# A hybrid decoder layer on eight cores: loads held back to set points, and one block's transposes spread

**Profile.** The page is one execution under the profiler, slowest core; times in us unless marked ns, Lnnn a source line. Parts: engine busy times, 40 slices in busy tenths (PEclk is TensorE's granted clock), DMA queues, the critical chain, the costliest instruction groups (busy, mean ns, idle before and its releaser), DMA issues.

```text
span 2053.8 us, 34093 instructions; the slowest of 8 cores (2042.5 to 2053.8 us)
## 1 busy us (share of the span) xinstructions
PE 1919.5 (93%) x9942; PEld 898.2 (44%) x10080; DVE 878.7 (43%) x1789; ACT 1036.9 (50%) x2076; POOL 658.4 (32%) x967
## 2 busy tenths in 40 slices
PE   1789999879999999999988999999999999999998
PEld 1455555434334444443444444444444444444443
DVE  3566777674333545567666523122121313131121
ACT  4555756559999999887785212121211212121111
POOL 2455666442222424355334423030302111020202
PEclk9999999989999999999999999999999999999999
DMA  9766864351001323333437764040211313040101
GB/s 297 238 138 128 202 168 133 113 158 56 34 13 57 91 57 106 88 101 113 132 113 155 185 150 148 1 134 11 90 54 62 82 45 100 11 134 11 62 6 47
DMA packets 112395, 206.52 MB, mean 101 GB/s; under 512 B 59096, under 2 KB 62168, under 8 KB 107992
## 3 DMA queue, kind: packets, MB, share of 16 engines
q1 hardware_dynamic: 108472, 178.65, 27.9%
q0 software_dynamic: 3744, 25.69, 7.8%
HBM read 166.55 MB, written 48.76 MB: 105 GB/s over the span
## 4 chain that ended last, share of the span: by engine, by line
PE 82%; DMA 5%; SPq 3%; issue 3%; ACT 3%; DVE 2%; POOL 1%; POOLq 0%; DVEq 0%; ACTq 0%
PE bank L611 81%; SPq L581 3%; ACT PT L587 1%; PE bank L618 1%; DMA w1f<-w 1%; DMA Wd<-wd 1%; DMA wstage<-wout 1%; DMA yg_scr<-yn 1%; DMA Wu<-wu 1%; DVE PT L590 0%; SPq L584 0%; DMA ckTb<-ck_scr 0%; DMA kpb<-kp_scr 0%; ACT Np L587 0%; POOL bag L590 0%
## 5 line engine op out<-in xcount | busy, mean ns | idle before, releaser
L587 ACT ACTIVATE PT<-bank 128x512 bf16<-128x512 f32 (+1 forms) x1088 | 555.2, 587 | 53.1 <-PE bank L611 48.9
L611 PE MATMUL bank<-Q,KT 96*128 96x512 bf16 (+3 forms) x1152 | 402.3, 364 | 5.7 <-ACT PT L587 2.9
L611 PE MATMUL bank<-PT,V 128*128 128x512 bf16 (+3 forms) x1114 | 381.1, 361 | 16.9 <-DVE PT L590 7.6
L611 PE MATMUL bank<-h2T,Wg 128*128 128x512 bf16 x1408 | 333.5, 379 | 2.5 <-DVE bag L1292 1.5
L587 ACT ACTIVATE sgt<-bank 128x512 bf16<-128x512 f32 x176 | 104.9, 596 | 457.1 <-PE bank L611 438.6
L611 PE MATMUL bank<-h2T,Wu 128*128 128x512 bf16 x1408 | 332.1, 379 | 2.4 <-DVE mixt L598 1.4
L611 PE MATMUL bank<-Wd,h1T 128*128 128x512 bf16 x1376 | 303.0, 379 | 5.5 <-DMA Wd<-wd 3.8
L590 DVE TENSOR_TENSOR h1T<-bank,sgt 128x512 bf16<-128x512 f32 x176 | 121.5, 691 | 379.5 <-PE bank L611 365.1
L611 PE MATMUL bank<-W,hT 128*128 128x512 bf16 (+2 forms) x1263 | 258.9, 358 | 20.1 <-ACT W L587 7.3
L611 PEld LDWEIGHTS bank<-Wd,h1T 128*128 128x128 bf16 x1408 | 137.6, 98 | 170.3 <-issue 5.0
L611 PEld LDWEIGHTS bank<-PT,V 128*128 128x128 bf16 x1152 | 109.8, 97 | 233.4 <-issue 196.0
(11 more groups left out here) (165 smaller groups left out, 2102.7 us busy)
## 6 DMA issues: line engine op xcount, KB each, us to landing
xt<-x SPq DMA_DIRECT2D x64, 512.0 KB, 4.8
x_scr<-xt SPq DMA_DIRECT2D x32, 512.0 KB, 2.6
xa<-x_scr SPq DMA_DIRECT2D x32, 512.0 KB, 3.6
xb<-x_scr SPq DMA_DIRECT2D x32, 512.0 KB
out<-xb SPq DMA_DIRECT2D x32, 512.0 KB
waf<-w_ada SPq DMA_DIRECT2D x4, 2048.0 KB
wadab<-w_ada POOLq DMA_DIRECT2D x8, 1024.0 KB, 10.8
yg_scr<-yn SPq DMA_DIRECT2D x32, 256.0 KB, 9.0
```

What stands on the lines that cost most here:

```text
L587: return OP("act", lambda g: g.activation(out=out, in_=in_, func=func, **kw), r, w)
L611: x = g.matmul(out, lhsT=l, rhs=rh, start=st, stop=sp, **kw)
```

**Old kernel.**

| what | before |
|---|---|
| median of three runs | 2056.93 us (2056.72 to 2064.18) |
| the profiled execution | 2055.5 us, span 2053.8 us on the slowest core |
| spans of the eight cores | 2042.5 to 2053.8 us |
| busy share of the span | TensorE 93%, ScalarE 50%, VectorE 43%, GpSimd 32% |
| memory traffic | 206.5 MB through the DMA queues, mean 101 GB/s |
| chain that ended last, by engine | TensorE 82%, DMA 5%, SyncE's queue 3%, issue 3%, ScalarE 3%, VectorE 2%, GpSimd 1% |
| DMA lines of that chain | w1f<-w 1%, Wd<-wd 1%, wstage<-wout 1%, yg_scr<-yn 1%, Wu<-wu 1% |

**Reference program.**

```python
for l in range(DEPTH):                                   # DEPTH = 1; x is (8, 4096, 1024) f32
    mod = (jax.nn.silu(c) @ w_ada[l] + b_ada[l])[:, None, :]
    sh1, sc1, g1, sh2, sc2, g2 = jnp.split(mod, 6, axis=-1)
    h = rmsnorm(x, pre_norm_mix[l]) * (1.0 + sc1) + sh1
    z = h @ w_in[l]                                      # 2208 columns
    cq, ckv, kpe, rq, rk, rv, rg = jnp.split(z, offsets, axis=-1)
    y_mla = rmsnorm(mla_group(cq, ckv, kpe, ...), mla_out_norm[l])   # causal attention, 8 heads of 96, v 64
    y_ret = retention_group(rq, rk, rv, rg, ...)                     # 4 heads, chunks of 128
    mix = jnp.concatenate([y_mla, y_ret], axis=-1) @ w_out[l]
    x = x + g1 * rmsnorm(mix, post_norm_mix[l])
    h = rmsnorm(x, pre_norm_ffn[l]) * (1.0 + sc2) + sh2
    f = (jax.nn.silu(h @ w_gate[l]) * (h @ w_up[l])) @ w_down[l]     # 2816 wide
    x = x + g2 * rmsnorm(f, post_norm_ffn[l])
return x
```

**Patch.** Seven things are done, none of which adds or takes away arithmetic. (1) The four token tiles of the second block (`load_x(1)`), the value weights `Wvf` and the decay mask `Dm` wait for the casts of the second chunk of `waf` (`held`); the load of the fifth projection group, which reuses that chunk's memory, waits for the same casts and is recorded earlier. (2) The stores of the rotary tables (`spread`) wait for the last projection matmul recorded by then. (3) The transposes and scaling of the second block are split into four calls of two column groups, one behind each tile of the last part of the first block. (4) The statistics of the second block's tiles (`xst`) come two by two behind parts 0 and 1 and not one by one behind parts 0 to 3. (5) The output weights `wout` are no longer loaded at the record of the second attention block; their eight loads are filled in between the scores of the first block. (6) Each of these loads waits for the last score matmul recorded before it. (7) The placing of buffers takes a start for its seeds, which is 0 and so as before; the three pieces of the diff for this are left out.

```diff
@@ -660,7 +661,9 @@
         lst = []
         for j in range(4):
             xt = S.buf("xt", D)
-            dma("sp", xt.v, dr["x"][(sb * 4 + j) * 128:(sb * 4 + j + 1) * 128, :], w=[xt])
+            x = dma("sp", xt.v, dr["x"][(sb * 4 + j) * 128:(sb * 4 + j + 1) * 128, :], w=[xt])
+            if sb == 1:
+                x.deps.update(held)
             lst.append(xt)
         return lst
 
@@ -682,7 +685,10 @@
                 dmat(hT.v[:, j * D:(j + 1) * D].rearrange("p (c n) -> p c n", c=8), xn.v[:, j * D:(j + 1) * D], r=[(xn, j)], w=[(hT, j)])
         hT = S.buf("hT", 8 * 512, BF16)
 
+        part = [-1]
+
         def scaled():
+            part[0] += 1
             if sb == 0:
                 for c in range(8):
                     bk = c // 2
@@ -694,7 +700,7 @@
                         act(v, src, AF.Identity, [PSB[bk], a1, sh1], [(hT, (0, c))], scale=a1.v[:, c:c + 1], bias=sh1.v[:, c:c + 1])
                 return
             if sb == 1:
-                for c in range(8):
+                for c in range(2 * part[0], 2 * part[0] + 2):
                     if c % 2 == 0:
                         bk = trbank()
                         tr([(PSbf[bk][:, q * 512 + j * 128:q * 512 + (j + 1) * 128], xn.v[:, j * D + (c + q) * 128:j * D + (c + q + 1) * 128])
@@ -802,17 +808,21 @@
         act(fN.v, fs_.v, AF.Sin, [fs_], [fN], scale=-TURN)
         tabD = S.key("tabD")
 
-        def spread():
+        def spread(after):
 
             for k, t_ in enumerate((fC, fN, fS)):
-                dma("sp", bass.AP(dr["tab"].tensor, k * 128 * 512, [[512, 128], [1, 512]]), t_.v, r=[t_], w=[(tabD, k)])
+                x = dma("sp", bass.AP(dr["tab"].tensor, k * 128 * 512, [[512, 128], [1, 512]]), t_.v, r=[t_], w=[(tabD, k)])
+                x.deps.add(after)
         return Ct, St, tabD, spread
 
 
+    held = []
     for ch in range(4):
         wb = S.buf(f"wab{ch}", 8 * 512, BF16)
         for q in range(4):
-            cp(("dve", "act", "dve", "pool")[q], wb.v[:, q * 1024:(q + 1) * 1024], wa[ch].v[:, q * 1024:(q + 1) * 1024], [wa[ch]], [(wb, q)])
+            x = cp(("dve", "act", "dve", "pool")[q], wb.v[:, q * 1024:(q + 1) * 1024], wa[ch].v[:, q * 1024:(q + 1) * 1024], [wa[ch]], [(wb, q)])
+            if ch == 1:
+                held.append(x)
         lst = []
         for m in range(4):
             for k in range(8):
@@ -864,17 +874,21 @@
         zc[0] += 1
         return b
 
+    late = [None]
+
     def zmm(hT, j, gi, bk):
         a, n = groups[gi]
-        mm([(PS[bk][:, 0:n], hT.v[:, j * D + c * 128:j * D + (c + 1) * 128], W1v[gi][:, c, :], c == 0, c == 7, {}) for c in range(8)],
+        late[0] = mm([(PS[bk][:, 0:n], hT.v[:, j * D + c * 128:j * D + (c + 1) * 128], W1v[gi][:, c, :], c == 0, c == 7, {}) for c in range(8)],
            [hT, W1[gi]], [PSB[bk]])
 
     Wvf = S.buf("Wvf", 2 * 512)
-    dma("sp", Wvf.v.rearrange("p (c n) -> p c n", c=2), dr["wkv"][:, 512:1024].rearrange("(c p) n -> p c n", p=128), w=[Wvf])
+    x = dma("sp", Wvf.v.rearrange("p (c n) -> p c n", c=2), dr["wkv"][:, 512:1024].rearrange("(c p) n -> p c n", p=128), w=[Wvf])
+    x.deps.update(held)
     for c in range(2):
         ts("pool", Wv.v[:, c * 512:(c + 1) * 512], Wvf.v[:, c * 512:(c + 1) * 512], sm("kvg", c), ALU.mult, 0.0, ALU.add,
            [Wvf, smallc], [(Wv, c)])
-    dma("sp", Dm.v, dr["dmask"], w=[Dm])
+    x = dma("sp", Dm.v, dr["dmask"], w=[Dm])
+    x.deps.update(held)
     dma("sp", wk.v, dr["wkc"], w=[wk])
 
     adar = S.ring("wadab", 1, 8 * 512, BF16)
@@ -1194,11 +1208,13 @@
                 for j in range(4):
                     z_part(0, hT, R, j, (part,))
                     if part == 3:
+                        scale_h()
                         follow(j)
                 if part == 1:
                     ada_load(ada_list[0])
-                xst(part)
-            scale_h()
+                if part < 2:
+                    xst(2 * part)
+                    xst(2 * part + 1)
         if sb == NSB - 1:
             latents(sb - 1, RS[sb - 1], 3)
             for j in range(4):
@@ -1239,7 +1255,7 @@
         if sb == 5:
             b_weights()
         if sb == 1:
-            spread()
+            spread(late[0])
         hT = hT2
 
     x1D = S.key("x1D")
@@ -1310,11 +1326,14 @@
     trset[0] = (5, 6, 7)
     Wo = [S.buf(f"Wo{i}", 2 * D, BF16) for i in range(4)]
 
-    def load_wo():
-        for c in range(8):
+    last = {}
+
+    def load_wo(c):
+        if True:
             for hf in range(2):
                 f = S.buf("wstage", 512)
-                dma("sp", f.v, dr["wout"][c * 128:(c + 1) * 128, hf * 512:(hf + 1) * 512], w=[f])
+                x = dma("sp", f.v, dr["wout"][c * 128:(c + 1) * 128, hf * 512:(hf + 1) * 512], w=[f])
+                x.deps.add(last["s"])
                 ts("pool", Wo[c // 2].v[:, c % 2 * D + hf * 512:c % 2 * D + (hf + 1) * 512], f.v, ogh.v[:, c:c + 1], ALU.mult, 0.0, ALU.add, [f, ogh], [(Wo[c // 2], (c, hf))])
 
     ffw = {}
@@ -1418,10 +1437,9 @@
             for j in range(2, 4):
                 fill.insert(3 * (j - 2), _freeze(lambda: retention(NSB - 1, RS[NSB - 1], j, None)))
             fill += ql
+            fill = merge(fill, [_freeze(lambda: load_wo(c)) for c in range(8)])
             dens = 1.3
         else:
-            if si == 1:
-                load_wo()
             fill += (ql if si + 1 < NSB else []) + outproj(order[si - 1], yms[si - 1])
         if si == 5:
             nb = len(fill)
@@ -1449,7 +1467,7 @@
             t = k0 // 4
             cols = 0
             for o, kb, c0 in parts:
-                mm([(PS[bk][:, o:o + 512 - c0], KT[t][h // 4].v[0:96, h % 4 * 512 + (kb % 4) * 128:h % 4 * 512 + (kb % 4 + 1) * 128],
+                last["s"] = mm([(PS[bk][:, o:o + 512 - c0], KT[t][h // 4].v[0:96, h % 4 * 512 + (kb % 4) * 128:h % 4 * 512 + (kb % 4 + 1) * 128],
                      Qcur.v[0:96, h * 512 + c0:(h + 1) * 512], True, True, {})],
                    [(KT[t][h // 4], h), (KT[t][h // 4], "pe"), (Qcur, (h, 0)), (Qcur, (h, 1))], [PSB[bk]])
                 cols = o + 512 - c0
```

More of the change, by code:

```diff
@@ L307, in op, with place @@
         return op
-    def place(self, times=None):
-        for seed in range(200):
+    def place(self, times=None, first=0):
+        for seed in range(first, first + 200):
             plan = self._place(seed, times)
@@ L562 @@
 ROUNDS = 4
+SEED = 0
 def bcast(v, dims):
@@ L1611, in build_nc @@
         plan, best = S0.place(), None
-        for _ in range(ROUNDS):
+        for k in range(ROUNDS):
             S = Sched(plan)
@@ L1618, in build_nc @@
                 best = (S.model_time, plan)
-            plan = S0.place(S.times()) or best[1]
+            plan = S0.place(S.times(), SEED * (k + 1)) or best[1]
         S = Sched(best[1])
```

**Outcome.** The edit cost 0.83% of the run time.

The kernel became slower: 2078.98 us, median of six runs (2075.80 to 2081.68), beside 2061.85 us (2056.72 to 2067.97) for the kernel before, a ratio of 1.0083 with a 95% interval of 1.0060 to 1.0106. The profiled execution of the changed kernel took 2077.4 us. The spans of its cores lie between 2049.2 and 2075.9 us, 27 us apart, where they lay 11 us apart before; the mean of the eight spans rose from 2049.0 to 2059.7 us. So about 11 us were lost on an average core, and more on the slowest one, which sets the time.

The account below looks back on a forecast made before the run. TensorE was taken as 93% busy over the whole span, waiting on loads at the start and in the first attention block. Gains of 11 and 5 us gave 2056.9 - 16 = 2041 us, range 2029 to 2054.

Parts of the forecast that it names:

- The start: First 110 us, where loads feed TensorE late: last weight group earlier, less tokens' delay, plus spread transposes; 11 us gained.
- the last weight group 12 us earlier: Start: turning the queue order starts the last projection weight group's matmuls about 12 us earlier, 8 us of it from bytes.
- 4 us given back to the tokens: Start: the second block's tokens land later and still need their statistics on ScalarE, costing about 4 us.
- 3 us gained by spreading the transposes: Start: spreading the second block's transposes saves perhaps 3 of the 7.35 us between 103.17 and 110.52 us.
- The attention block: First attention block, 440 to 480 us: TensorE idles 12.8 of 40 us around output weights and their GpSimd scaling; 5 us gained.
- The other side: Delayed tokens keep the start's wait; moved weight scaling holds up first-block masks, costing 5 us: 2062 us; chance of slower 0.07.

**Why the prediction was wrong.**

The forecast was 2041 us, a gain of 16 us: 11 at the start and 5 in the first attention block. The kernel lost 17 us instead (2079 against 2062 us).

**Main cause, shown.** The order that the scheduler made of the changed kernel puts a 1 MB load of condition weights, issued by GpSimd, 0.24 us behind the last DMA transpose of a block's tokens, twice. The transposed tokens reached VectorE up to 29 us after the transpose was issued; VectorE, which works in order, stood still, and TensorE with it, up to 15.7 us at once, though the tokens were those of the next block. VectorE's wait for transposed tokens rose from at most 4 us to between 9 and 33 us by core. With these two loads put 4.6 to 7.5 us behind the transposes, every byte still moved and every other instruction in its place, the kernel took 2050.7 us, and the wait fell to 3.4 to 7.8 us. That is 28 us less by the medians, and 22 us when each kernel is set against the kernel before of its own rounds. With the loads left where they were but cut to 128 KB it took 2051.1 us. The same cut in the kernel before was worth only about 5 us, on one run. It takes closeness: in the kernel before the load stood 1.4 to 3.1 us behind the fourth block's last transpose, and VectorE waited at most 2.5 us there.

**Why the slowest core paid most.** How late the tokens came differs by core. Moving the loads took 17 us off the mean span (2059.7 to 2043.0 us), but 27 us off the longest one (2075.9 to 2049.3 us), and the time is that of the slowest core.

**The step that failed.** The sum held only the two stretches where loads are moved, the start and the first attention block, and put everything between and behind them at nothing without a reason. It took 2.5 MB out of a queue and moved weights inside another stage, and did not ask what a host scheduler that places every instruction anew would put side by side in the 300 us between. That stage, from the second block to the last projection, took 321.7 us and not 296.7 us on the mean of the cores. 17 of these 25 us came back with the two loads moved. The other 8 us are a remainder, and close to the 9 to 11 us for which TensorE waits for a load of keys at the end of that stage, behind loads of rotary tables. The kernel before has no such wait, and the kernel with the two loads later still has one of 9 to 11 us (by name on six of its cores). In the kernel before these table loads stood among the output weights in the queue. Moving the tables behind that load of keys only moved the wait to the next transfer, and the kernel stayed at 2076 to 2077 us, so what this wait costs by itself is not shown.

**The start** was too large by 7 us. The waits for the last two weight groups vanished as forecast, but the second block was ahead by 4 us and not 11 us: its first projection started at 105.1 us against 109.1 us, on the mean of the cores. The sum had the last weight group 12 us earlier, 4 us given back to the tokens and 3 us gained by spreading the transposes. The last group's first matmul came 7.1 us earlier (82.5 against 89.6 us), so that term was 5 us too large. The other two together took 3.1 us back where the sum had 1 us: the last tile of the first block now comes behind the second block's transposes, and these begin with a wait of 3.2 us for normalized tokens (core 2). Nor are the 4 us shown to come from the loads held back: the kernel with the output weights moved alone, which edits nothing at the start, began its second block at 103.8 us, 5 us earlier, since its order differs there as well.

**The attention block** gained more than forecast in its own stage, 10.5 us for 5 us: from the last projection to the first output projection 159.7 us and not 170.2 us. Most of it was moved and not saved. With the output weights moved alone this stage gained about 11 us too, yet that kernel took the time of the kernel before (2062.2 against 2059.0 us), as its projections ended some 6 us later, its output projections took 3 to 4 us longer and the rest 6 us longer. In the changed kernel the wait of 9 to 11 us for the load of keys stands shortly ahead of that stage.

**The other side** was named wrongly as well: the way to a slower kernel was to be the weight scaling on GpSimd holding up masks. That stage gained in every kernel with this part.

**The account**, on the mean of the cores: 4 gained at the start, 10.5 gained before the output projection, 17 lost to the collision, and a remainder of 8 lost in the same stage, probably to the table loads: 10.5 us slower, and 10.7 us were measured. Without the collision the change is a small gain, 5 us by the time (2050.7 against 2055.8 us) and 6 us by the mean span, and not the 16 us of the forecast.

**Open.** The changed kernel with its output weights loaded as before (the front part: the loads held back and the spread transposes) gave 2056.8 and 2058.7 us, and the output weights alone a ratio of 0.9998: neither puts the load 0.24 us behind the transpose. Nor do these times say what each part is worth, since the new order costs or saves time far from the edit: the kernel with the front part alone was 11 us ahead at the first output projection and lost 9.4 us behind it, where TensorE waited 7.2 to 9.0 us for the down-projection weights and not 0.7 to 3.8 us. Which of the items shifted which instruction was not tried. Nor was it shown why the delay differs so much between cores that run the same program.

**What to carry to other kernels.**

When a host scheduler orders everything, a change of a few dependencies is a change of the whole order: a sum over the places that were edited is half a prediction, so widen the range on the slow side for what the new order may set side by side, above all large loads of one queue right behind small, urgent transfers of another. In the trace after, look first at which wait is new and at what was issued within a microsecond ahead of it. A loss found this way can be had back by shifting single instructions by a few microseconds, as here. Writing the dependency on the urgent transfer into the program should do the same, which was not tried. And read a part alone by its stages: its total also holds what the new order does elsewhere.

**What the runs showed of the hardware.**

- A DMA transpose and a 1 MB load that start 0.24 us apart hold each other up. The tokens came 29 and 13 us after the issue on core 2, and the first load took 28.7 us to land, where the median of these loads is 11.0 us. With 7.5 us between them the tokens were scaled 11.5 us after the issue, and no load behind them took more than 12.5 us on that core. The cores differ: on core 4, with the same 0.24 us, the fourth block's tokens were scaled 11.5 us after the issue and the load took 14.2 us. At 0.97 us (one core, the output weights loaded as before) VectorE waited 5.4 us; at 1.4 to 3.1 us, in the kernel before, at most 2.5 us. The Trainium skill, "DMA: Bandwidth & Descriptors", section "Queues, rings and completion order", says that each DMA engine goes round its queues one packet at a time. The trace agrees as far as it goes: from 160 to 200 us both queues moved data, and the queue with the transposes used 75.4% of the engines' time for 3.92 MB, against 55.8% for 5.05 MB with the loads later, though with another mix of transfers.
- The order of queues alone does not tell the harm: with the output weights moved alone two transposes met the load at 166.7 us, took 10.55 us to issue, and cost nothing, since their tokens were needed 45 us later.
- The granted clock fell with the idle time: 0.88 and 0.85 in the two stretches where TensorE was busy 34.3 and 40.8 of 50 us, and 1.00 in the same stretches with the two loads later. Around the stop of 15.66 us it was 0.50, the lower of its two levels (1.2 of 2.4 GHz), from 188 to 204 us, and eight 128x512 matmuls at 201.85 us took 3.38 us; eight of the same line and shape at 275.68 us, at 1.00, took 1.90 us. So part of the loss is slower matmuls after each gap.
- A 32 KB store behind twelve small table loads was 11.4 us long in the chain, while the DMA engines were busy only 0.22 to 0.43 of the time (stretches of 5 us from 420 to 440 us). With the tables behind the keys that wait was gone, and the next transfer had one of 7.3 to 8.7 us.
